# Attention probabilities split in two halves, gate blocks moved to the front of the mixing stage, and its filler work, cache loads and late weight splits put in other places

## The chip, the cores and the metric

The kernel runs on eight cores of one Trainium2 chip, all with the same program. The metric is device time in microseconds of the slowest core. The engines are named as in the profile: PE (TensorE), DVE (VectorE), ACT (ScalarE), POOL (GpSimd) and SP (SyncE, which issues most DMAs). Each engine takes its instructions in the order in which they are written, and the engines meet only through semaphores.

## The reference, cut to what matters

One layer: half-step feed-forward, a mixer of two branches, half-step feed-forward, each with RMS norm and modulation. The mixer is what the change touches:

```python
xr, gr, q, k, v, fl, ga, gb = jnp.split(h @ p['w_in'], IN_SPLITS, axis=-1)
xc, new_buf = causal_conv(xr, conv_buf, p['conv_w'], p['conv_b'])
y_rnn, h_last = rg_lru(xc, h0, ...)             # the recurrent branch
a_out = jax.nn.gelu(gr) * y_rnn
logf = jax.nn.log_sigmoid(fl + p['b_fgt'])
att = attend(q, k, v, logf)                     # 16 heads of 64, softmax, decay from cumsum(logf)
z = jax.nn.sigmoid(ga) * (a_out @ p['w_br_rnn']) + jax.nn.sigmoid(gb) * (att @ p['w_br_att'])
x = x + (1 + mod[:, 5][:, None, :]) * (z @ p['w_out'])
```

There are 1024 prompt rows of width 1024 (attention is causal over them) and 8 sample sequences of 16 rows, each with a key and value cache of 1024 rows.

## The kernel before, in words

Each core owns 128 prompt rows and one sample sequence; what needs the whole context (recurrence, keys, values) is computed by each core for itself. Matmuls are done in three products of rounded halves (`mm3`, L457 to L459: hi by hi, lo by hi, hi by lo), so each 1 MB block of weights (`w_raw`, loaded by SP in `load_w`) is split before use: ACT copies it into `w_hi` (`split_w_hi`, L423), and DVE or POOL subtracts to get `w_lo` (`split_w_lo`, L432). `LO_ENGINE` says which of the two, block by block: POOL up to block B_P2+3, DVE from B_P2+4 on. `LOAD_AT` and `SPLIT_AT` (L131 to L148) work out, from ring slots and the order of work, ahead of which item of the list a block is loaded and split.

The first part of the mixer (`P1_BLOCKS`, L50) makes xr, gr, k and q in four column groups; in its course DVE runs the recurrence (`recur`, eight times, from `proj_vector`), whose last operation multiplies by the gelu of gr made by ACT. The second stage is a list of items, `MIX` (L57 to L69), which every engine walks through in the same order, each doing its own share of an item:

- `("v", i, m)`: values of column group i for the m-th tile of rows, stored to DRAM (`v_st`). 36 items.
- `("rs", kind, n)`: PE's products of a row block with the core's sample rows; from the second of a pair on, DVE sums them (`sum_samples`, `s_sum`).
- `("ga", n)`, `("gb", n)`: a gate block for the prompt rows; at the odd ones ACT takes the sigmoid of rows and samples (`gate_scalar`). `("brr", n)`: a block of the recurrent branch's output.
- `("prep", t)`: queries of heads.
- `("step", h)`: a pipeline over the 16 heads. PE does the values of head h-2 (`head_values`, L1639), the transposes of the probabilities of head h-1 (`head_turn`, L1625), and the scores of head h (L1615 to L1617). ACT copies the transposed probabilities out of PSUM, rounded (`pT_hi`, L1672), takes the exponential of the scores (L1677) and rounds keys for later heads. DVE scales the output of head h-2 (`o_rows`, L1699 to L1705), takes the row minimum of the (negated) scores (`stat`, L1709), and then makes the rest `pT_lo` (L1712). On even steps from 4 on, a finished pair of heads is transposed and split (`att_hi`, `att_lo`, L1717).
- `("scores", g)`, `("turn", g)`, `("values", g)`, `("out_s", g)`: attention of the sample rows over the caches; `("bra", n)`: output blocks of the attention branch.

v, row blocks and sample sums stand between the steps, up to step 8; steps 8 to 17 follow each other with nothing between them. SP loads keys, queries and values for later heads in `step_sync`, and in steps 8 to 11 (`mix_sync`) also the sample decay `fs` and the first half of the caches (`load_cache_k`, `load_cache_v`). Behind the list, `late_scalar` and `late_vector` (L1997, L2021) finish the output blocks and the norm, and split the first blocks of the second feed-forward part (B_FFN2 and on).

Of the kernel before, what the change touches and what calls it, by code (L numbers as in the profile page):

```python
# [49 lines left out]
P1_BLOCKS = [(kind, i) for i in range(4) for kind in ("xr", "gr", "k", "q")]  # L50


def v_jobs(i, first, end):
# [4 lines left out]
    v_jobs(0, 0, 2) + [("rs", "ga", 0)] + v_jobs(0, 2, 3) + [("ga", 0)] + v_jobs(0, 3, 4) + [("rs", "ga", 1)] + v_jobs(0, 4, 6) +  # L58
    [("ga", 1)] + v_jobs(0, 6, 7) + [("rs", "ga", 2)] + v_jobs(0, 7, 9) + [("ga", 2), ("prep", 0)] +
    v_jobs(1, 0, 1) + [("rs", "ga", 3)] + v_jobs(1, 1, 2) + [("prep", 1)] + v_jobs(1, 2, 3) + [("ga", 3)] + v_jobs(1, 3, 4) +  # L60
    [("rs", "brr", 0)] + v_jobs(1, 4, 5) + [("prep", 2)] + v_jobs(1, 5, 6) + [("brr", 0)] + v_jobs(1, 6, 7) +
    [("rs", "brr", 1), ("prep", 3)] + v_jobs(1, 7, 9) + [("step", 0), ("brr", 1)] +
    v_jobs(2, 0, 1) + [("rs", "brr", 2)] + v_jobs(2, 1, 2) + [("step", 1)] + v_jobs(2, 2, 3) + [("brr", 2), ("step", 2)] +
    v_jobs(2, 3, 4) + [("rs", "brr", 3)] + v_jobs(2, 4, 6) + [("step", 3), ("brr", 3)] + v_jobs(2, 6, 7) + [("rs", "gb", 0)] +
    v_jobs(2, 7, 9) + [("step", 4), ("gb", 0)] +
    v_jobs(3, 0, 1) + [("rs", "gb", 1)] + v_jobs(3, 1, 2) + [("step", 5)] + v_jobs(3, 2, 3) + [("gb", 1)] + v_jobs(3, 3, 4) +
    [("rs", "gb", 2), ("step", 6)] + v_jobs(3, 4, 6) + [("gb", 2)] + v_jobs(3, 6, 7) + [("rs", "gb", 3), ("step", 7)] +
    v_jobs(3, 7, 9) + [("gb", 3)] + [("step", h) for h in range(8, 18)] +
    [("scores", 0), ("step", 18), ("bra", 0), ("turn", 0), ("bra", 1), ("scores", 1), ("values", 0), ("bra", 2),  # L69
     ("out_s", 0), ("turn", 1), ("bra", 3), ("values", 1), ("zturn", 0), ("out_s", 1)])  # L70
# [2333 lines left out]
```

## Time and profile before

| what | value |
|---|---|
| median of 3 runs | 1635.04 us (1634.28 to 1717.43) |
| profiled execution | 1632.23 us |
| its span, slowest core (3) | 1630.3 us |
| spans of the eight cores | 1619.6 to 1630.3 us |
| mean granted clock of the cores | 0.95 to 0.96 |
| PE busy | 1487.6 us (91%) |
| DVE busy | 947.9 us (58%) |
| ACT busy | 586.1 us (36%) |
| POOL busy | 448.0 us (27%) |

The median stands beside a run at 1634.28, so two of the three lie within 0.8 us. The profile is one execution of its own, on the slowest of its cores. Busy time counts each engine alone, and they overlap; "granted clock" is the share of full speed (2.4 GHz) that PE was given. In a timeline row the bracket holds the idle time of that engine ahead of the instruction, and what released it. The start of the second stage lies at about 1139 us of the span, the late part at about 1423 to 1500, the second feed-forward part behind it.

### The profile page before, as it was taken

What the parts mean: (1) busy time and instruction counts of PE and PEld (TensorE: products, weight loads), DVE (VectorE), ACT (ScalarE), POOL (GpSimd) and SP (SyncE); (2) the same over time, 40 slices, a digit from 0 to 9 for tenths busy, and PEclk for the clock granted to TensorE, in tenths of its full rate; (3) what the DMA queues carried; (4) which work ended last, traced back from release to release, by engine and by line L of the source; (5) the groups of instructions that cost most, each with busy time, mean ns of one, the idle gap of its engine ahead of it and who ended that gap; (6) DMA issues with size and microseconds to landing.
All of it is one profiled execution on the core that took longest, in us unless ns stands there. A gap on an engine that the chain in (4) does not pass through costs nothing. (4 is left out here: it accounts for less than half of the span.)

```text
span 1630.3 us, 24304 instructions; the slowest of 8 cores (1619.6 to 1630.3 us)
## 1 busy us (share of the span) xinstructions
PE 1487.6 (91%) x10213; PEld 1388.4 (85%) x10213; DVE 947.9 (58%) x1410; ACT 586.1 (36%) x838; POOL 448.0 (27%) x210
## 2 busy tenths in 40 slices
PE   1497999999999999999998899998999997797997
PEld 1297999999999999999996899998888886576775
DVE  5976467664666647542237665875345454447664
ACT  3441311111111111111126557457245454236654
POOL 3453332332323323323233422522421112000000
PEclk9697999999999999999999999999899997598999
DMA  8623224142232422311000322222468677454772
GB/s 244 225 64 118 104 78 145 62 156 104 78 129 78 155 103 79 130 52 43 36 27 4 103 97 88 96 96 81 121 206 239 182 194 229 152 178 176 270 269 84
DMA packets 65998, 206.94 MB, mean 127 GB/s; under 512 B 5984, under 2 KB 31344, under 8 KB 52192
## 3 DMA queue, kind: packets, MB, share of 16 engines
q1 hardware_dynamic: 63488, 200.45, 37.1%
q10 hardware_dynamic: 2400, 4.93, 0.8%
q8 instruction: 81, 1.33, 0.3%
q14 instruction: 29, 0.24, 0.0%
HBM read 190.30 MB, written 15.05 MB: 126 GB/s over the span
## 5 line engine op out<-in xcount | busy, mean ns | idle before, releaser
L457 PE MATMUL psum<-acts,w_hi 128*128 128x348 f32 (+1 forms) x1440 | 467.1, 324 | 25.5 <-DVE acts L706 24.0
L458 PE MATMUL psum<-acts,w_hi 128*128 128x348 f32 (+1 forms) x1440 | 465.4, 323 | 0.0
L459 PE MATMUL psum<-acts,w_lo 128*128 128x348 f32 (+1 forms) x1440 | 462.6, 321 | 0.0
L432 POOL TENSOR_TENSOR w_lo<-w_raw,w_hi 128x2048 fp32r<-128x2048 f32 x53 | 248.0, 4678 | 401.6 <-ACT w_hi L423 401.6
L423 ACT ACTIVATE w_hi<-w_raw 128x2048 fp32r<-128x2048 f32 x106 | 202.4, 1912 | 296.8 <-PE psum L459 190.8
L457 PEld LDWEIGHTS psum<-acts,w_hi 128*128 128x128 f32 x1440 | 272.0, 189 | 30.2 <-issue 25.3
L573 DVE CUSTOM_DVE_ANT_0 ada_junk<-ada_w,c_rep 128x1024 f32<-128x1024 f32 x168 | 279.0, 1661 | 26.6 <-DMA b_ada<-in_b_ada 12.4
L458 PEld LDWEIGHTS psum<-acts,w_hi 128*128 128x128 f32 x1440 | 271.7, 189 | 1.1 <-issue 0.2
L459 PEld LDWEIGHTS psum<-acts,w_lo 128*128 128x128 f32 x1440 | 271.9, 189 | 0.0
L820 DVE SCALAR_TENSOR_TENSOR x<-psum,mods,x 128x328 f32<-128x328 f32 (+1 forms) x352 | 160.6, 485 | 77.0 <-PE psum L459 76.8
L457 PE MATMUL psum<-u_hi,w_hi 128*128 128x348 f32 (+1 forms) x528 | 173.7, 329 | 12.9 <-POOL u_lo L816 7.2
L432 DVE TENSOR_TENSOR w_lo<-w_raw,w_hi 128x2048 fp32r<-128x2048 f32 x53 | 122.6, 2320 | 97.2 <-ACT w_hi L423 97.2
L805 DVE TENSOR_TENSOR gu<-psum,gu 128x348 f32<-128x348 f32 (+1 forms) x66 | 34.2, 518 | 243.7 <-PE psum L459 163.1
L458 PE MATMUL psum<-u_lo,w_hi 128*128 128x348 f32 (+1 forms) x528 | 171.3, 325 | 0.0
L459 PE MATMUL psum<-u_hi,w_lo 128*128 128x348 f32 (+1 forms) x528 | 170.9, 324 | 0.0
L816 POOL TENSOR_TENSOR u_lo<-gu,u_hi 128x348 fp32r<-128x348 f32 (+1 forms) x66 | 81.7, 1237 | 276.8 <-ACT u_hi L798 276.8
L798 ACT ACTIVATE u_hi<-gu 128x348 fp32r<-128x348 f32 (+1 forms) x66 | 32.7, 496 | 280.3 <-DVE gu L805 280.3
L457 PEld LDWEIGHTS psum<-u_hi,w_hi 128*128 128x128 f32 x528 | 100.9, 191 | 14.8 <-issue 7.4
L457 PE MATMUL psum<-w_hi,acts 128*128 128x256 f32 (+2 forms) x320 | 98.8, 309 | 12.3 <-DVE v_st L1315 6.9
L458 PEld LDWEIGHTS psum<-u_lo,w_hi 128*128 128x128 f32 x528 | 101.3, 192 | 0.1
L459 PEld LDWEIGHTS psum<-u_hi,w_lo 128*128 128x128 f32 x528 | 100.9, 191 | 0.0
L458 PE MATMUL psum<-w_lo,acts 128*128 128x256 f32 (+2 forms) x320 | 96.6, 302 | 0.0
(305 smaller groups left out, 2084.4 us busy)
## 6 DMA issues: line engine op xcount, KB each, us to landing
w_raw<-in_w_blocks SPq DMA_DIRECT2D x106, 1024.0 KB, 7.0
ada_w<-in_w_ada SPq DMA_DIRECT2D x88, 512.0 KB, 4.3
v_ctx<-v_st SPq DMA_DIRECT2D x32, 256.0 KB, 3.4
kf<-k_ctx SPq DMA_DIRECT2D x32, 256.0 KB, 7.3
vs<-v_ctx SPq DMA_DIRECT2D x16, 512.0 KB, 7.2
k_ctx<-st ACTq DMA_DIRECT2D x8, 512.0 KB, 2.7
kc<-in_cache_k SPq DMA_DIRECT2D x4, 1024.0 KB, 7.8
vc<-in_cache_v SPq DMA_DIRECT2D x4, 1024.0 KB, 7.5
```

What stands on the lines that cost most here:

```text
L423: eng.activation(w_hi[m][:], w_raw[n][:], ACT.Copy).then_inc(sem("w_hi_done"), 1)
L432: eng.tensor_tensor(w_lo[m][:], w_raw[n][:], w_hi[m][:].bitcast(F32), ALU.subtract).then_inc(sem(f"w_lo_{name}"), 1)
L457: eng.matmul(out, w[0], act[0], start=first, stop=False)
L458: eng.matmul(out, w[0], act[1], start=False, stop=False)
L459: return eng.matmul(out, w[1], act[0], start=False, stop=last)
L573: eng.tensor_tensor_reduce(ada_junk[:], ada_w[n % ADA_RING][:], c_rep[:, s, :], 1.0, 0.0, ALU.mult, ALU.add, mods[:, n // KT, n % KT, s:s ...
L798: eng.activation(ffn_u(t, c)[0], ffn_gu(n, c), ACT.Copy).then_inc(sem("u_hi0"), 1)
L805: eng.tensor_tensor(ffn_gu(n, c), up_bank(n, 1)[:, 0:ffn_width(c)], ffn_gu(n, c), ALU.mult).then_inc(sem("u_done0"), 1)
L816: eng.tensor_tensor(lo, ffn_gu(n, c), hi.bitcast(F32), ALU.subtract).then_inc(sem("u_lo0"), 1)
L820: last = eng.scalar_tensor_tensor(xt[:, d, at], bank[:, local], mods[:, gate, d, s:s + 1], xt[:, d, at], ALU.mult, ALU.add)
```

## The change

- In the last group of the first part, k comes before gr.
- `MIX` begins with ga: sums and block of ga 0 ahead of the first v item, and all four ga blocks within the first nine v items. One sum (`sums_both`) makes the samples of both ga pairs, and the sample gates are items of their own (`gs`).
- gb blocks, their sums and the last v items stand between steps 4 and 12: there is filler ahead of every step up to 10 and of step 12. Steps 10 and 11, and 12 to 17, follow each other directly.
- The first two blocks of the second stage (B_P2, B_P2+1) get their `w_lo` on DVE in place of POOL, behind recur 6 and recur 7.
- `head_turn`, `pT_hi`, `pT_lo` and `head_values` work in two halves of four key tiles each, with a semaphore count for each half. DVE's order in a step is: o, first half of `pT_lo`, minimum, second half.
- `fs` and the first caches are fetched at steps 12 to 15, block B_LATE+2 (bra 2) from step 14.
- ACT does its part of step 18 before that of the first sample scores.
- In the late part, block B_FFN2+1 is split earlier, block B_FFN2+2 later.

```diff
-P1_BLOCKS = [(kind, i) for i in range(4) for kind in ("xr", "gr", "k", "q")]
+P1_BLOCKS = [(kind, i) for i in range(4) for kind in (("xr", "gr", "k", "q") if i < 3 else ("xr", "k", "gr", "q"))]
...
-    v_jobs(0, 0, 2) + [("rs", "ga", 0)] + v_jobs(0, 2, 3) + [("ga", 0)] + v_jobs(0, 3, 4) + [("rs", "ga", 1)] + v_jobs(0, 4, 6) +
-    [("ga", 1)] + v_jobs(0, 6, 7) + [("rs", "ga", 2)] + v_jobs(0, 7, 9) + [("ga", 2), ("prep", 0)] +
-    v_jobs(1, 0, 1) + [("rs", "ga", 3)] + v_jobs(1, 1, 2) + [("prep", 1)] + v_jobs(1, 2, 3) + [("ga", 3)] + v_jobs(1, 3, 4) +
-    [("rs", "brr", 0)] + v_jobs(1, 4, 5) + [("prep", 2)] + v_jobs(1, 5, 6) + [("brr", 0)] + v_jobs(1, 6, 7) +
+    [("rs", "ga", 0), ("ga", 0)] + v_jobs(0, 0, 2) + [("rs", "ga", 1), ("ga", 1), ("rs", "ga", 2)] + v_jobs(0, 2, 3) + [("ga", 2)] +
+    v_jobs(0, 3, 5) + [("rs", "ga", 3)] + v_jobs(0, 5, 6) + [("prep", 0)] + v_jobs(0, 6, 8) + [("ga", 3), ("gs", 0), ("gs", 1)] +
+    v_jobs(0, 8, 9) + v_jobs(1, 0, 1) + [("prep", 1)] + v_jobs(1, 1, 3) +
+    [("rs", "brr", 0)] + v_jobs(1, 3, 4) + [("prep", 2)] + v_jobs(1, 4, 6) + [("brr", 0)] + v_jobs(1, 6, 7) +
     [("rs", "brr", 1), ("prep", 3)] + v_jobs(1, 7, 9) + [("step", 0), ("brr", 1)] +
     v_jobs(2, 0, 1) + [("rs", "brr", 2)] + v_jobs(2, 1, 2) + [("step", 1)] + v_jobs(2, 2, 3) + [("brr", 2), ("step", 2)] +
-    v_jobs(2, 3, 4) + [("rs", "brr", 3)] + v_jobs(2, 4, 6) + [("step", 3), ("brr", 3)] + v_jobs(2, 6, 7) + [("rs", "gb", 0)] +
-    v_jobs(2, 7, 9) + [("step", 4), ("gb", 0)] +
-    v_jobs(3, 0, 1) + [("rs", "gb", 1)] + v_jobs(3, 1, 2) + [("step", 5)] + v_jobs(3, 2, 3) + [("gb", 1)] + v_jobs(3, 3, 4) +
-    [("rs", "gb", 2), ("step", 6)] + v_jobs(3, 4, 6) + [("gb", 2)] + v_jobs(3, 6, 7) + [("rs", "gb", 3), ("step", 7)] +
-    v_jobs(3, 7, 9) + [("gb", 3)] + [("step", h) for h in range(8, 18)] +
+    v_jobs(2, 3, 4) + [("rs", "brr", 3)] + v_jobs(2, 4, 6) + [("step", 3), ("brr", 3)] + v_jobs(2, 6, 9) + [("step", 4)] +
+    v_jobs(3, 0, 2) + [("rs", "gb", 0), ("step", 5)] + v_jobs(3, 2, 4) + [("step", 6), ("gb", 0), ("rs", "gb", 1)] + v_jobs(3, 4, 5) +
+    [("step", 7)] + v_jobs(3, 5, 7) + [("step", 8), ("gb", 1), ("rs", "gb", 2)] + v_jobs(3, 7, 8) + [("step", 9)] + v_jobs(3, 8, 9) +
+    [("gb", 2), ("rs", "gb", 3), ("step", 10), ("step", 11), ("gb", 3)] + [("step", h) for h in range(12, 18)] +
     [("scores", 0), ("step", 18), ("bra", 0), ("turn", 0), ("bra", 1), ("scores", 1), ("values", 0), ("bra", 2),
      ("out_s", 0), ("turn", 1), ("bra", 3), ("values", 1), ("zturn", 0), ("out_s", 1)])
 MIX_AT = {item: n for n, item in enumerate(MIX)}
+MIX_SCALAR = list(MIX)
+MIX_SCALAR[MIX_AT["scores", 0]], MIX_SCALAR[MIX_AT["step", 18]] = ("step", 18), ("scores", 0)
...
-        LOAD_AT[_b] = max(LOAD_AT[_b], MIX_AT["step", 12])
+        LOAD_AT[_b] = max(LOAD_AT[_b], MIX_AT["step", 14])
...
+    if _b == B_P2 + 2:
+        SPLIT_AT[_b] = 0
...
-LO_ENGINE = ["vector" if b >= B_P2 + 4 else "gpsimd" for b in range(N_BLOCKS)]
+LO_ENGINE = ["vector" if b >= B_P2 + 4 or b in (B_P2, B_P2 + 1) else "gpsimd" for b in range(N_BLOCKS)]
...
             recur(2 * i)
+            if i == 3:
+                split_w_lo(eng, B_P2, "vector")
             recur(2 * i + 1)
+        split_w_lo(eng, B_P2 + 1, "vector")
...
     def head_turn(eng, h):
         eng.wait_ge(sem("pa_exp"), h + 1)
-        if h:
-            eng.wait_ge(sem("pa_pl"), h)
-        for kb in range(KT):
-            last = eng.transpose(psum[:, 1024 + 128 * kb:1024 + 128 * kb + 128], pr[:, 128 * kb:128 * kb + 128], ident[:])
-        last.then_inc(sem("pa_t"), 1)
+        for half in range(2):
+            if h:
+                eng.wait_ge(sem("pa_pl"), 2 * h - 1 + half)
+            for kb in range(4 * half, 4 * half + 4):
+                last = eng.transpose(psum[:, 1024 + 128 * kb:1024 + 128 * kb + 128], pr[:, 128 * kb:128 * kb + 128], ident[:])
+            last.then_inc(sem("pa_t"), 1)
...
-        for half, probs in enumerate((pT_hi, pT_lo)):
-            for kb in range(KT):
-                last = eng.matmul(pv_bank, probs[:, kb, :], vs[n][:, kb, :],
-                                  start=(half == 0 and kb == 0), stop=(half == 1 and kb == KT - 1))
+        for half in range(2):
+            eng.wait_ge(sem("pa_pl"), 2 * h + 1 + half)
+            for probs in (pT_hi, pT_lo):
+                for kb in range(4 * half, 4 * half + 4):
+                    last = eng.matmul(pv_bank, probs[:, kb, :], vs[n][:, kb, :], start=(kb == 0 and probs is pT_hi),
+                                      stop=(kb == KT - 1 and probs is pT_lo))
         last.then_inc(sem("pa_pv"), 1)
...
-            eng.wait_ge(sem("pa_t"), h)
-            if h >= 2:
-                eng.wait_ge(sem("pa_pv"), h - 1)
-            eng.activation(pT_hi[:], psum[:, 1024:2048].rearrange("p (k n) -> p k n", k=KT), ACT.Copy).then_inc(sem("pa_ph"), 1)
+            for half in range(2):
+                eng.wait_ge(sem("pa_t"), 2 * h - 1 + half)
+                if h >= 2:
+                    eng.wait_ge(sem("pa_pv"), h - 1)
+                eng.activation(pT_hi[:, 4 * half:4 * half + 4, :], ps[2 + half].rearrange("p (k n) -> p k n", k=4),
+                               ACT.Copy).then_inc(sem("pa_ph"), 1)
...
+        def rest_of_half(half):
+            if 1 <= h < H + 1:
+                eng.wait_ge(sem("pa_ph"), 2 * h - 1 + half)
+                eng.tensor_tensor(pT_lo[:, 4 * half:4 * half + 4, :], ps[2 + half].rearrange("p (k n) -> p k n", k=4),
+                                  pT_hi[:, 4 * half:4 * half + 4, :].bitcast(F32), ALU.subtract).then_inc(sem("pa_pl"), 1)
+
+        rest_of_half(0)
         if h < H:
             eng.wait_ge(sem("pa_s"), h + 1)
             eng.tensor_reduce(stat[:, 8 + h:9 + h], psum[:, 0:1024], AX.X, ALU.min).then_inc(sem("pa_mn"), 1)
-        if 1 <= h < H + 1:
-            eng.wait_ge(sem("pa_ph"), h)
-            eng.tensor_tensor(pT_lo[:], psum[:, 1024:2048].rearrange("p (k n) -> p k n", k=KT),
-                              pT_hi[:].bitcast(F32), ALU.subtract).then_inc(sem("pa_pl"), 1)
+        rest_of_half(1)
...
-                if item[1] == 8:
+                if item[1] == 12:
                     acts_free(eng)
                     eng.dma_start(fs_f, fs_dram).then_inc(sem("fs_loaded"), 16)
-                if item[1] in (8, 9):
-                    load_cache_k(eng, 0, item[1] - 8)
-                if item[1] in (10, 11):
-                    load_cache_v(eng, 0, item[1] - 10)
+                if item[1] in (12, 13):
+                    load_cache_k(eng, 0, item[1] - 12)
+                if item[1] in (14, 15):
+                    load_cache_v(eng, 0, item[1] - 14)
...
+            elif item == ("rs", "ga", 3):
+                sums_both(eng, s_sum[:], "ga", 2)
+            elif kind == "rs" and item[2] % 2 and item[1] != "ga":
                 sum_samples(eng, *item[1:])
...
-        split_w_hi(eng, B_FFN2)
+        split_w_hi(eng, B_FFN2 + 1)
         out_scalar(eng, 1)
         sqrt_table(eng, 2)
-        split_w_hi(eng, B_FFN2 + 2)
         for k in range(KT):
             eng.wait_ge(sem("x_mixed"), k + 1)
             eng.activation(sq2[:, k, :], x_own[:, k, :], ACT.Square).then_inc(sem("sq_ready2"), 1)
         norm_root(eng, 2, 0)
         h_hi(eng, 2, 0)
-
-    def sums_both(eng, dst, kind):
+        split_w_hi(eng, B_FFN2 + 2)
...
             if j == 0:
+                split_w_lo(eng, B_FFN2 + 1, "vector")
```

## Rows read from the trace of the kernel before

**Rows 1.** Windows, core 3: time, busy by engine, PE clock, DMA share, GB/s.

```profile
1275.00:1336.00 61.00, 57.47 (x468) 52.45 (x467) 28.82 (x43) 30.78 (x42) 9.58 (x4) 0.94 0.70 188
...
1336.00:1423.00 87.00, 62.92 (x309) 53.43 (x308) 38.39 (x66) 34.63 (x52) 14.11 (x6) 0.69 0.60 187
```

**Rows 2.** Lines, 1275 to 1423: busy us, mean ns; idle before, releasers.

```profile
L1639 PE MATMUL psum<-vs,pT_hi 128*128 128x128 f32 x104 | 18.3, 331 | 24.6 <-DVE pT_lo L1712 21.3 <-DVE s_sum L1436 3.4
...
L1712 DVE TENSOR_TENSOR pT_lo<-psum,pT_hi 128x1024 fp32r<-128x1024 f32 x13 | 15.8, 1215 | 0.1
...
L432 DVE TENSOR_TENSOR w_lo<-w_raw,w_hi 128x2048 fp32r<-128x2048 f32 x6 | 14.2, 2374 | 14.6 <-ACT w_hi L423 14.6
...
L423 ACT ACTIVATE w_hi<-w_raw 128x2048 fp32r<-128x2048 f32 x7 | 13.2, 1905 | 2.5 <-PE psum L459 2.5
...
L1705 DVE SCALAR_TENSOR_TENSOR o_rows<-psum,stat,o_tmp 128x64 f32<-128x64 f32 x14 | 4.0, 284 | 0.5
...
L1750 PE MATMUL psum<-kc,qd 128*32 128x512 f32 x16 | 3.9, 1062 | 0.0
...
L1443 ACT ACT_TABLE_LOAD x2 | 2.6, 1283 | 0.0
```

**Rows 3.** Timeline of PE, step 2: start, duration, instruction; [idle before, releaser].

```profile
1257.20 1.00 PE L1639 MATMUL psum<-vs,pT_hi 128*128 128x128 f32 x8
...
1258.93 1.06 PE L1625 MATMUL psum<-ident,pr 128*128 128x128 f32 x8
...
1259.75 0.48 PE L1615 MATMUL psum<-k_hi,q_both 128*128 128x512 f32 x1
...
1260.82 0.45 PE L457 MATMUL psum<-w_hi,aout 128*128 128x512 f32 x1
...
1263.67 0.28 PE L457 MATMUL psum<-w_hi,acts 128*128 128x256 f32 x1
...
1266.60 1.08 PE L1423 MATMUL psum<-w_raw,h_s 128*32 128x128 f32 x32
```

**Rows 4.** Timeline of step 9, all engines.

```profile
1342.01 1.11 PE L1639 MATMUL psum<-vs,pT_hi 128*128 128x128 f32 x8 [2.33 <-DVE pT_lo L1712]
...
1345.94 1.23 DVE L1709 TENSOR_REDUCE stat<-psum 128x1 f32<-128x1024 f32 x1 [1.09 <-PE psum L1617]
...
1348.35 0.69 PE L1639 MATMUL psum<-vs,pT_hi 128*128 128x128 f32 x2 [2.45 <-DVE pT_lo L1712]
```

**Rows 5.** Windows: two stretches that begin with an idle PE.

```profile
1288.00:1300.00 12.00, 11.00 (x59) 10.42 (x60) 4.70 (x10) 4.20 (x6) 1.08 (x1) 0.72 0.83 229
...
1348.00:1357.00 9.00, 7.01 (x30) 6.53 (x30) 2.74 (x6) 2.83 (x5) 2.35 (x1) 0.63 1.02 284
```

**Rows 6.** Timeline: two operations on 128x512 out of PSUM.

```profile
1263.87 0.69 DVE L1452 TENSOR_TENSOR ga_rows<-psum,ga_rows 128x512 f32<-128x512 f32 x1 [0.49 <-PE psum L459]
...
1448.02 0.60 ACT L1835 ACTIVATE z<-psum 128x512 fp32r<-128x512 f32 x1 [4.53 <-PE psum L1830]
```

**Rows 7.** Timeline: the recurrent tail and the start of the second stage.

```profile
1125.50 1.24 DVE L1232 TENSOR_TENSOR it<-it,xc 128x1040 f32<-128x1040 f32 x1 [10.38 <-ACT xpad L1128]
...
1132.15 0.30 DVE L1250 TENSOR_TENSOR gl<-gl,xc 128x144 f32<-128x144 f32 x1
...
1138.54 1.24 DVE L1232 TENSOR_TENSOR it<-it,xc 128x1040 f32<-128x1040 f32 x1 [6.08 <-ACT xpad L1128]
...
1138.95 0.55 PE L457 MATMUL psum<-w_hi,acts 128*128 128x256 f32 x1 [5.22 <-ACT own_tmp L1072]
...
1150.61 0.58 PE L457 MATMUL psum<-w_hi,acts 128*128 128x256 f32 x1 [2.89 <-DVE v_st L1315]
...
1193.41 0.39 PE L457 MATMUL psum<-w_hi,acts 128*128 128x256 f32 x1 [2.29 <-DVE v_st L1315]
```

**Rows 8.** Timeline of PE: the first bra block and a late block.

```profile
1422.93 0.77 PE L457 MATMUL psum<-w_hi,att 128*128 128x512 f32 x1 [2.79 <-DVE att L1717]
...
1487.67 0.66 PE L457 MATMUL psum<-w_hi,h 128*128 128x512 f32 x1 [1.81 <-DVE w_lo L432]
```

More of the change, by code:

```diff
@@ L1339, in rows_bank @@
         return ps[ROWS_BANK - 1] if kind == "out" and n >= 2 else ps[ROWS_BANK]
-    GATE_MOVED = {"ga": 0, "gb": 4}
+    GATE_MOVED = {("ga", 0): (1, 3), ("ga", 1): (2, 4), ("gb", 0): (5, 6), ("gb", 1): (7, 8)}
     MIXED = {"brr": 0, "bra": 4, "zs": 8}
@@ L1346, in wait_gates @@
     def wait_gates(eng, kind, j):
-        eng.wait_ge(sem("gates_moved"), GATE_MOVED[kind] + 2 * j + 1)
+        eng.wait_ge(sem("gates_moved"), GATE_MOVED[kind, j][0])
     def wait_sample_gates(eng, kind, j):
-        eng.wait_ge(sem("gates_moved"), GATE_MOVED[kind] + 2 * j + 2)
+        eng.wait_ge(sem("gates_moved"), GATE_MOVED[kind, j][1])
     def wait_mixed(eng, kind, j):
@@ L1393, in sums_at @@
     def sums_at(kind, n):
-        return 512 * SUM_BANK + (256 * (n // 2) if kind in ("bra", "out") else 256) + 128 * (n % 2)
+        return 512 * SUM_BANK + (256 * (n // 2) if kind in ("ga", "bra", "out") else 256) + 128 * (n % 2)
     def rows_samples(eng, kind, n, values_before):
@@ L1402, in rows_samples @@
             eng.wait_ge(sem(f"w_loaded{slot}"), 16 * (use + 1))
-            if half == 0 and pair:
+            if half == 0 and kind != "ga":
                 eng.wait_ge(sem("rows_ssum"), pair)
@@ L1439, in gate_scalar, with sample_gate_scalar @@
     def gate_scalar(eng, kind, n):
-        j, rows, samples = n // 2, ga_rows if kind == "ga" else gb_rows, ga_s if kind == "ga" else gb_s
+        j, rows = n // 2, ga_rows if kind == "ga" else gb_rows
         eng.wait_ge(sem("rows_full"), ROW_BLOCKS.index(block_of(kind, n)) + 1)
         eng.activation(rows[:, 512 * j:512 * j + 512], ps[ROWS_BANK], ACT.Sigmoid).then_inc(sem("gates_moved"), 1)
-        eng.wait_ge(sem("rows_ssum"), rows_pair(kind, n) + 1)
-        eng.activation(samples[:, j, :], s_sum[:, j, :], ACT.Sigmoid).then_inc(sem("gates_moved"), 1)
+        if kind == "gb":
+            sample_gate_scalar(eng, kind, j)
+    def sample_gate_scalar(eng, kind, j):
+        eng.wait_ge(sem("rows_ssum"), rows_pair(kind, 2 * j) + 1)
+        eng.activation((ga_s if kind == "ga" else gb_s)[:, j, :], s_sum[:, j, :], ACT.Sigmoid).then_inc(sem("gates_moved"), 1)
     def brr_vector(eng, n):
@@ L1631, in head_values @@
         n = h % 2
-        eng.wait_ge(sem("pa_pl"), h + 1)
         eng.wait_ge(sem(f"v_loaded{n}"), 16 * (h // 2 + 1))
@@ L1675, in step_scalar @@
             if h:
-                eng.wait_ge(sem("pa_t"), h)
+                eng.wait_ge(sem("pa_t"), 2 * h)
             eng.activation(pr[:], psum[:, 0:1024], ACT.Exp, bias=stat[:, 8 + h:9 + h], scale=-1.0,
@@ L1739, in sample_scores @@
             eng.wait_ge(sem("pa_exp"), H)
-            eng.wait_ge(sem("pa_pl"), H)
+            eng.wait_ge(sem("pa_pl"), 2 * H)
         else:
@@ L1897, in mix_scalar @@
     def mix_scalar(eng):
-        for at, item in enumerate(MIX):
+        for at, item in enumerate(MIX_SCALAR):
             kind = item[0]
@@ L1903, in mix_scalar @@
                 gate_scalar(eng, *item)
+            elif kind == "gs":
+                sample_gate_scalar(eng, "ga", item[1])
             elif kind == "prep":
@@ L1935, in mix_vector @@
                 v_vector(eng, *item[1:])
-            elif kind == "rs" and item[2] % 2:
+            elif item == ("rs", "ga", 3):
+                sums_both(eng, s_sum[:], "ga", 2)
+            elif kind == "rs" and item[2] % 2 and item[1] != "ga":
                 sum_samples(eng, *item[1:])
@@ L2013, in late_scalar, with sums_both @@
         h_hi(eng, 2, 0)
-    def sums_both(eng, dst, kind):
+        split_w_hi(eng, B_FFN2 + 2)
+    def sums_both(eng, dst, kind, pairs=1):
         eng.wait_ge(sem("rows_sampled"), ROW_BLOCKS.index(block_of(kind, 3)) + 1)
         eng.tensor_reduce(dst, psum[:, 512 * SUM_BANK:512 * SUM_BANK + 512].rearrange("p (j w c) -> p j c w", j=2, w=2), AX.X,
-                          ALU.add).then_inc(sem("rows_ssum"), 1)
+                          ALU.add).then_inc(sem("rows_ssum"), pairs)
     def late_vector(eng):
```

## The prediction, made before the changed kernel was run

> **What bounds the kernel now.** I read the spans and clocks of the cores first: the profiled core (3) ends last and no die lags, so its trace speaks for the kernel. The page's busy shares say that TensorE (PE) is the bound over the whole span, so the question is only where PE does not run, or runs slowly. The 40 slices show its granted clock drop around 1140 and, far deeper, in 1340 to 1430. The change touches nothing before 1125. The windows of that region show two different stretches [rows 1]. Up to 1336 PE is busy 57.47 of 61 us at a granted clock of 0.94. In the next 87 us it is busy only 62.92, and at 0.69: a mean of the two levels, so more than half of this stretch ran at 1.2 instead of 2.4 GHz. DMA moves the same 187 GB/s in both, so it isn't what differs. The lines of the same time say who holds PE [rows 2]: 24.6 us of idle stand before `head_values` (L1639), 21.3 of it released by `pT_lo` on DVE (L1712).
>
> Why it waits is seen in a step that nothing fills, step 9 [rows 4]. Transposes and scores follow the values; at 1345.94 DVE begins the row minimum (1.23), then `pT_lo` (1.21 [rows 2]), and only then PE resumes, at 1348.35, 2.45 late. One such step lasts 1348.35 - 1342.01 = 6.34 us, of which 3.9 are PE's. Each gap is paid twice: the stretch behind it has a clock of 0.63, where one behind another kind of gap has 0.72 [rows 5].
>
> PE's prices at full clock come from step 2, which is filled [rows 3]: values 1.73 (1257.20 to 1258.93), transposes 0.82, scores 1.07, a 512-column row block 2.85, a v tile 2.93 (1263.67 to 1266.60), sample sums about 1.0. From the transposes of step 4 (1275.09) to bra 0 (1422.93), 147.8 us, the kernel does 13 transposes and 13 values (104 matmuls each), 12 scores, 9 v tiles, 4 gb blocks, 3 sample sums and the sample scores (3.9 [rows 2]): 33.2 + 12.8 + 26.4 + 11.4 + 3.0 + 3.9, with pair turns 91.3 us. PE was busy 120.4 in the two windows, so the low clock cost 29 and the idle time 27.6.
>
> **Part by part.**
>
> *Start (P1 order, ga first, two `w_lo` on DVE).* Before, PE starts at 1138.95 and stops 2.89 us for v_st at 1150.61 and 2.29 at 1193.41 [rows 7]. Now rs ga 0 and ga 0 (3.9 us of work, at the low clock about 6) come first and end near 1145; v(0,0) then waits for `w_lo` of block B_P2+1, which stands on DVE behind recur 7. recur 6 itself runs 6.95 (1125.50 to 1132.45 [rows 7]); it can't finish before the gelu of `gr` 3, which stands later on ACT now and moves to about 1138.9 (my estimate: before, recur 7 got its input at 1138.54 [rows 7]). Then 2.37 [rows 2] + 6.95 + 2.37: v(0,0) starts near 1150.6. By then the old order had done 7.0 us of work, the new 3.9; the later wait of 2.29 and the 2.89 go, for one of 5.4. I take 0. Below: -4, if gelu isn't late. Above: +6, if recur 7 is as slow as it was beside POOL (it ran to about 1150, 11.7 us). The load of ga 1 now waits on SP for rs ga 0 and DVE's split; its block is due some 6 us after v(0,0), so I cost it at nothing, with the +6 as what it costs without that cover. POOL loses two splits; only k_rest stands behind them there, far ahead of its use.
>
> *Fill spread over steps 0 to 11.* rs gb 0 moves behind step 4 (-1.0 before, +1.0 after). Work from step 4 to bra 0 becomes 92.3. Unfilled are now 10 to 11 and 12 to 17 instead of 8 to 17.
>
> *Halves.* Same PE work, same bytes; each `pT_hi` and `pT_lo` becomes two of 128x512, about 0.60 and 0.69 [rows 6] against 1.21 [rows 2]; 16 heads add 0.15 us to DVE and some 0.2 to ACT each, hidden while PE is the bound. From the transposes of an unfilled step: hi 0 to 1.15; o (three small ones, about 0.8 with their waits; 0.28 for L1705 [rows 2]) to 0.9; lo 0 1.2 to 1.9; scores end 2.05; first half of values to 2.9; minimum 2.1 to 3.3; lo 1 to 3.95; second half of values to 4.85. So 4.85 instead of 6.34, a wait of 1.1 instead of 2.45.
>
> *What is late next: ACT and DVE, whose order is fixed.* gb splits now stand ahead of step 4, 7, 10 and 12, and bra 1 before step 12. `w_hi` 1.905, `w_lo` 2.37 [rows 2]. Behind the waiting split on DVE stand the step's o, lo 0, minimum and lo 1, and PE waits for these. Worked out as above, with the splits in their places: 2.7 at v(3,1) (att_lo of step 4 behind `w_lo` of gb 1), 2.3 before the values of step 7 (sums of the gb pair), 4.0 before those of step 10 (sums behind `w_lo` gb 3 and bra 0), 1.1 (step 11), 6.6 around step 12 (sigmoid 0.60 for gb 3 with its table load of 1.28 [rows 2], exp's load after it, `w_hi` and `w_lo` of bra 1), 2.3 (step 13), 1.1, 1.1, 2.9 (step 16, split of `fs`), 1.6 before bra 0. Sum 25.7, against 27.6: the gaps hardly shrink in sum, they are fewer and stand further apart. So the low clock costs less: I take 14 instead of 29 (6, if only the stretch behind step 12 falls; 22, if each gap pulls the clock down as now [rows 5]). 92.3 + 25.7 + 14 = 132.0; 147.8 before: -15.8, and -1.0 for rs gb 0: **-16.8**.
>
> In the row above the two table loads count 2 x 1.28, as the trace has them. The Trainium skill ("ScalarE: Activation LUTs", section "What ACT_TABLE_LOAD costs") says that a switch costs a drain of about 1.38 us beside the load of 1.283. The load agrees with the row [rows 2]; no row here shows the drain. By the page the sum would be 2.8 us higher, since the two switches stand on the path here; it speaks against putting gb 3 between steps 11 and 12.
>
> *Caches.* fs, kc and vc move from steps 8 to 11 to steps 12 to 15, bra 2 to step 14. On SP they stand behind the values of steps 12 to 15; scores 0 needs kc some 20 us later. Cost 0; the price without cover is rival B.
>
> *bra 0 and late.* bra 0 waits 2.79 for att (L1717) [rows 8]; min and att_lo remain 1.6 of it (in the sum); the clock behind gains 1. `w_lo` of block B_FFN2+1 was 1.81 late [rows 8], and now is split during j = 0; -1.8, and Square no longer queues behind a split of B_FFN2+2: -0.7. Cover for that split now: PE still has the first FFN2 block to run (about 3 us); without it +1.9.
>
> **Sum:** 0 - 16.8 - 1.0 - 2.5 = -20.3. The profiled execution took 1632.23 (its span 1630.3): 1611.9. The median of the runs shown, 1635.04, is 2.8 above it: 1614.7.
>
> **Rivals.** The forecast (F) by its own ends: -4 to -8 for gelu and clock, +8 for the clock, +6 for the start: 1606 to 1624.
>
> *A, the clock stays up.* With the gaps apart and short, the head stage mostly runs at 2.4 GHz: low clock 4 instead of 14, the stalls at 12 and 10 half as long (-5): about 1600 (1592 to 1604). For it: 0.94 in the filled stretch with gaps of 2.3 [rows 1]. Against it: 0.72 behind one single gap there [rows 5]. The Trainium skill ("TensorE: Matmul & The Clock Gate", Part 1) says that there are two levels, and which holds follows from how busy the engine has lately been; by it, shorter gaps may not lower the clock at all.
>
> *C, halving buys nothing.* The steps are set by the queues of ACT and DVE and not by the chain that is halved: each half then waits for the splits ahead of it, and the low clock stays at 29 less what fewer unfilled steps give (3): -3 and -2.5, about 1629 (1624 to 1636). For it: 14.2 us of `w_lo` and 13.2 of `w_hi` in this window [rows 2]. Against it: in step 9 nothing is ahead of DVE [rows 4].
>
> *B, the caches become the bound (the other side).* 7 MB (kc 2, vc 2, bra 2's block 1, values 2) now fall into about 33 us from step 12 to scores 0. At 187 GB/s [rows 1] this takes 37: +4, hidden by the order (vc is not due). It decides when the rate falls to 130 GB/s (54 us, +21): then the gain is gone, about 1640 (1636 to 1650). Against it: 284 GB/s in 1348 to 1357 [rows 5].
>
> **How the numbers follow.** F 0.50, A 0.22, C 0.20, B 0.06, worse 0.02. The forecast is F: 1615. From A's middle, 1598 (half of A's 0.22 below, 0.09), to C's end, 1636 (B and worse above, 0.08): 0.82 within 1598 to 1636; F alone 1606 to 1624. Two per cent, about what a measurement of this kernel can tell from no change, is 32.7 us: faster is below 1602.3, most of A and a little of F: 0.20. Slower, above 1667.7: 0.02. Same: 0.78.
>
> **What would show it.** Right: v(0,0) starts near 1150.6 after a wait of about 5; PE's wait before L1639 falls from 24.6 to under 15 and is released by the half `pT_lo`; an unfilled step lasts about 4.85; clock from step 4 to bra 0 well above 0.8; the longest stall is at step 12 behind `w_lo`. Wrong: a clock as low as now (C), DMA as releaser of scores 0 (B), v(0,0) later than 1156.

## The result and the profile after

The changed kernel takes 1617.3 us (median of 16 runs) where the one before takes 1636.9 in the same session: a ratio of 0.988 (95% interval 0.986 to 0.990). Forecast were 1615 and a range of 1598 to 1636. Its profiled execution took 1617.58, with a span of 1615.8 on core 7. In some executions, of either kernel, some of the cores run at a lower granted clock and the time is some per cent longer; the ratios, and the medians of the experiments below, leave these out (the change then takes 1616.7).

Which core ends last changes from execution to execution, so I compare stages by their mean over the eight cores of the profiled execution. The marks are instructions of PE in the timelines: its first product of the second stage, the scores of step 0, the transposes in step 4, the first product of bra 0, the first turned rows of the last feed-forward part (`u_rows`), and the end of PE's last product. The stage from step 4 to bra 0 is called the head stage below.

| stage, us (mean of 8 cores) | before | after | forecast of the difference |
|---|---|---|---|
| start of second stage to step 0 | 80.4 | 83.8 | 0 |
| step 0 to step 4 | 53.6 | 52.5 | -1.0 |
| step 4 to bra 0 | 147.6 | 127.4 | -15.8 |
| bra 0 to `u_rows` | 75.2 | 71.8 | -3.5 |
| `u_rows` to the end | 124.4 | 125.5 | 0 |

The stages sum to -20.1, where -20.3 was forecast, but by misses of opposite sign: 3.4 worse at the start, 1.2 worse from bra 0 on, 4.4 better in the head stage. That the total came out so near is luck. The change and the seven kernels below that share its start give 83.1 to 84.0 for the first stage, so half a microsecond is its noise; for the stage from step 0 to step 4 it is larger (52.2 to 55.1 over all).

The two windows of the head stage and the lines in it, on core 7 after the change; they answer to [rows 1, 2]:

```profile
1278.00:1338.00 60.00, 55.34 (x483) 51.50 (x483) 30.42 (x54) 29.78 (x52) 11.90 (x5) 0.97 0.67 176
1338.00:1406.00 68.00, 52.49 (x333) 43.05 (x331) 37.94 (x68) 34.44 (x53) 11.85 (x5) 0.82 0.78 237
```

```profile
L1651 PE MATMUL psum<-vs,pT_hi 128*128 128x128 f32 x108 | 18.6, 299 | 16.7 <-DVE pT_lo L1724 10.8 <-DVE s_sum L1442 5.9
```

PE's clock in the second window is 0.82 where it was 0.69, and the window is 68 us where it was 87; DMA moves 237 GB/s instead of 187. The wait of PE before the values fell from 24.6 to 16.7, where I had said under 15; 10.8 of it is released by the half `pT_lo`, 5.9 by the sample sums (`s_sum`).

The waits of PE, in its timeline on core 7; they answer to [rows 4, 7, 8]:

```profile
1150.24 0.58 PE L460 MATMUL psum<-w_hi,acts 128*128 128x256 f32 x1 [5.53 <-DVE w_lo L435]
...
1194.22 0.55 PE L460 MATMUL psum<-w_hi,acts 128*128 128x256 f32 x1 [3.54 <-DVE v_st L1321]
...
1314.27 0.30 PE L1651 MATMUL psum<-vs,pT_hi 128*128 128x128 f32 x1 [2.48 <-DVE s_sum L1442]
...
1348.14 0.66 PE L1651 MATMUL psum<-vs,pT_hi 128*128 128x128 f32 x2 [3.42 <-DVE s_sum L1442]
...
1371.42 0.45 PE L1651 MATMUL psum<-vs,pT_hi 128*128 128x128 f32 x1 [5.04 <-DVE pT_lo L1724]
...
1387.71 0.30 PE L1636 MATMUL psum<-ident,pr 128*128 128x128 f32 x1
...
1391.66 0.33 PE L1651 MATMUL psum<-vs,pT_hi 128*128 128x128 f32 x1 [0.74 <-DVE pT_lo L1724]
...
1392.61 0.30 PE L1636 MATMUL psum<-ident,pr 128*128 128x128 f32 x1
...
1405.99 0.77 PE L460 MATMUL psum<-w_hi,att 128*128 128x512 f32 x1 [1.25 <-DVE att L1735]
...
1456.16 0.33 PE L2006 MATMUL psum<-ident,outs_rows 128*128 128x128 f32 x1 [2.53 <-DVE outs_rows L2040]
...
1480.43 0.57 PE L2116 MATMUL psum<-ident,u_rows 128*128 128x128 f32 x2 [2.19 <-DVE u_rows_s L2235]
```

An unfilled step without a split ahead lasts 1392.61 - 1387.71 = 4.90 us. v(0,0) starts at 1150.24 after 5.53. The two long waits of the head stage stand before the values of steps 10 (3.42) and 13 (5.04). What fills the second, on ACT and DVE:

```profile
1362.69 1.05 ACT L1605 ACTIVATE k_hi<-kf 128x1024 fp32r<-128x1024 f32 x1
1363.75 1.28 ACT L1449 ACT_TABLE_LOAD   x1
...
1365.05 0.60 ACT L1449 ACTIVATE gb_rows<-psum 128x512 f32<-128x512 f32 x1
...
1365.74 1.90 ACT L426 ACTIVATE w_hi<-w_raw 128x2048 fp32r<-128x2048 f32 x1
...
1367.54 1.07 ACT L1685 ACTIVATE pT_hi<-psum 128x512 fp32r<-128x512 f32 x2
1367.67 2.29 DVE L435 TENSOR_TENSOR w_lo<-w_raw,w_hi 128x2048 fp32r<-128x2048 f32 x1 [5.53 <-ACT w_hi L426]
...
1368.63 1.28 ACT L1691 ACT_TABLE_LOAD   x1
...
1370.60 0.68 DVE L1724 TENSOR_TENSOR pT_lo<-psum,pT_hi 128x512 fp32r<-128x512 f32 x1
```

Sigmoid with its table, `w_hi` of bra 1, then `w_lo` on DVE, then the first half of `pT_lo`: the chain that I had at step 12. The values of step 13 are the first that wait for it.

### The profile page after: what moved, and what is told of

Read it like the earlier page. It is cut to its first block and busy times, and to the rows that moved or that the text cites. A ratio compares the mean times of both kernels' runs of the same rounds, so it can differ in the third digit from the quotient of the medians.

```text
span 1615.8 us, 24350 instructions; the slowest of 8 cores (1598.1 to 1615.8 us)
## 1 busy us (share of the span) xinstructions
PE 1473.8 (91%) x10213; PEld 1374.9 (85%) x10213; DVE 942.8 (58%) x1427; ACT 585.1 (36%) x854; POOL 438.6 (27%) x208
## 5 line engine op out<-in xcount | busy, mean ns | idle before, releaser
L435 POOL TENSOR_TENSOR w_lo<-w_raw,w_hi 128x2048 fp32r<-128x2048 f32 x51 | 239.6, 4699 | 376.6 <-ACT w_hi L426 376.6
L435 DVE TENSOR_TENSOR w_lo<-w_raw,w_hi 128x2048 fp32r<-128x2048 f32 x55 | 127.6, 2323 | 93.7 <-ACT w_hi L426 93.6
```

The lines of the kernel that those rows point to most:

```text
L435: eng.tensor_tensor(w_lo[m][:], w_raw[n][:], w_hi[m][:].bitcast(F32), ALU.subtract).then_inc(sem(f"w_lo_{name}"), 1)
```

## The experiments

All times of a stage are means over the cores of the one profiled execution, as in the table; where kernels share the code of the head stage, these means lie within 1 us (127.2 to 128.1). Ratios are against the kernel before, on the same chip.

**Is the gain the halves?** The changed kernel with whole probabilities (`head_turn`, `head_values`, `step_scalar`, `step_vector` and the sample scores' wait from the kernel before):

```diff
-        for half in range(2):
-            eng.wait_ge(sem("pa_pl"), 2 * h + 1 + half)
-            for probs in (pT_hi, pT_lo):
-                for kb in range(4 * half, 4 * half + 4):
+        eng.wait_ge(sem("pa_pl"), h + 1)
+        for half, probs in enumerate((pT_hi, pT_lo)):
+            for kb in range(KT):
...
-        rest_of_half(0)
```

> The changed kernel (1617.3) with the probabilities whole again: one copy, one rest and one block of values per head; order, fill, splits and caches stay as changed. My theory: the unfilled steps 11 and 13 to 17 go back from 4.9 to 6.3 us (+8), and the clock behind them falls to the low level again (+3 to +8): 1627 to 1634, with PE's wait before the values of an unfilled step at about 2.4 instead of 0.7 to 1.0. Rival (halving buys nothing, the steps are set by the splits queued on ACT and DVE): 1616 to 1620.

Measured: 1630.2, ratio 0.998 (0.997 to 0.999); 143.1 us from step 4 to bra 0 in place of 127.4. Of the 20 us that this stage had gained, 16 go with the halves. That halving buys nothing (rival C) is out. And the halves alone, put into the kernel before:

> The kernel before (1636.9) with the halves alone; order, fill, splits and caches as before. My theory: ten unfilled steps in a row, each 1.4 us shorter, and a clock that is less often low: 1614 to 1624, that is, most of the gain of the change. Rival one (the gain is the spread fill): 1632 to 1637. Rival two (the two parts need each other, as ten halved steps in a row still keep the clock low): 1624 to 1630.

Measured: 1628.6, ratio 0.996 (0.994 to 0.998); 140.1 us. My theory missed; the time lies in the range of rival two (the parts need each other), but for another reason than the clock that it names, as the lines of PE from step 4 to bra 0 and the DMA issues behind 1336 show (core 6):

```profile
L1641 PE MATMUL psum<-vs,pT_hi 128*128 128x128 f32 x105 | 20.8, 330 | 22.8 <-DMA vs<-v_ctx 10.3 <-DVE pT_lo L1714 8.8 <-DVE s_sum L1436 3.6
```

```profile
vs<-v_ctx SPq DMA_DIRECT2D x8, 512.0 KB, 6.7
w_raw<-in_w_blocks SPq DMA_DIRECT2D x4, 1024.0 KB, 10.1
kc<-in_cache_k SPq DMA_DIRECT2D x2, 1024.0 KB, 8.6
kf<-k_ctx SPq DMA_DIRECT2D x8, 256.0 KB, 10.0
vc<-in_cache_v SPq DMA_DIRECT2D x2, 1024.0 KB, 14.4
```

The wait for `pT_lo` fell to 8.8 (21.3 before), but 10.3 us of waits for the loads of values (`vs`) took its place, on every core (9.6 to 11.5). A 512 KB load of values took 6.7 us from issue to landing, against 4.2 in the kernel before. In steps 8 to 11 SP issues keys, queries and values of later heads and the caches too; the last keys are fetched in step 12.

**Does the move of the caches make room?** The same old fill in the changed kernel, once with the caches at the old steps (all of this diff) and once at the new (its first two lines, with the rest of that list):

```diff
-    [("gb", 2), ("rs", "gb", 3), ("step", 10), ("step", 11), ("gb", 3)] + [("step", h) for h in range(12, 18)] +
+    v_jobs(3, 7, 9) + [("gb", 3)] + [("step", h) for h in range(8, 18)] +
...
-                if item[1] == 12:
+                if item[1] == 8:
```

> The changed kernel with the fill as before (steps 8 to 17 follow each other) and the caches at steps 8 to 11 as before, bra 2 from step 12; halves, start and late part stay as changed. In the halves-alone run the steps got shorter at first, and then PE waited 0.9 to 3.3 us per step for the loads of values (vs from v_ctx), beside the cache loads. Theory DMA (faster steps run into the caches): the same here, 147.6 us from step 4 to bra 0 become about 140, total 1626 to 1632. Rival clock (ten short gaps in a row keep the clock low whatever the DMA does): also 1626 to 1632; the next kernel tells the two apart.

> The changed kernel with the fill as before and nothing else undone: ten halved steps in a row, caches at steps 12 to 15. Theory DMA: steps 8 to 11 now run without the caches at about 4.9 us, waits for vs move behind step 12, and from step 4 to bra 0 it takes 132 to 136 us: 1620 to 1626. Rival clock: as with the caches at 8 to 11, within 2 us of that run, 1626 to 1632.

Measured: 1627.8, ratio 0.994 (0.992 to 0.996) and 139.6 us with the caches at 8 to 11; 1616.5, ratio 0.988 (0.985 to 0.991) and 126.8 us with them at 12 to 15. The rival (clock) is out: the same ten halved steps in a row take 12.8 us less, more than the theory asked for. The decay `fs`, the caches and bra 2 were always moved together, so which of these loads matters most isn't shown. The lines of PE in the head stage, first kernel (core 0), then second (core 2):

```profile
L1652 PE MATMUL psum<-vs,pT_hi 128*128 128x128 f32 x104 | 20.5, 329 | 26.8 <-DMA vs<-v_ctx 14.3 <-DVE pT_lo L1725 8.8 <-DVE s_sum L1443 3.6
```

```profile
L1652 PE MATMUL psum<-vs,pT_hi 128*128 128x128 f32 x108 | 19.5, 309 | 15.2 <-DMA vs<-v_ctx 8.1 <-DVE s_sum L1443 3.6 <-DVE pT_lo L1725 3.5
```

And the second says more: with the old fill the head stage is as short as in the changed kernel (126.8 against 127.4, the latter with 1.0 us more work in it). Beside the halves and the moved caches the spread fill gives nothing in time.

**The two parts that are left, by themselves**, in the kernel before: the caches alone (diff), then the caches and the halves.

```diff
-                if item[1] == 8:
+                if item[1] == 12:
...
-        LOAD_AT[_b] = max(LOAD_AT[_b], MIX_AT["step", 12])
+        LOAD_AT[_b] = max(LOAD_AT[_b], MIX_AT["step", 14])
```

> The kernel before with the caches at steps 12 to 15 and bra 2 from step 14, nothing else. Theory (whole probabilities take 6.3 us or more per step, in which the loads of values always land in time; the caches only matter to faster steps): 145 to 149 us from step 4 to bra 0, 1632 to 1637. Rival (the move of the caches is the gain, and halving adds little): 1618 to 1626.

> The kernel before with two of the change's parts: the halves, and the caches at steps 12 to 15 with bra 2 from step 14. Start, fill and late part as before. Halves with the caches at 8 to 11 gave 140.1 us from step 4 to bra 0, halves and new caches with the old fill 126.8. Theory (these two parts are the gain of the head stage, and the spread fill gives nothing): 125 to 128 us there (91.3 of it work), 1612 to 1617 in all, as low as the whole change or lower, since the start costs nothing here. Rival (the new start or the late part is needed for it): 1620 to 1630.

Measured: caches alone 1635.9, ratio 0.9995 (0.998 to 1.001), 149.0 us; both 1622.5, ratio 0.990 (0.987 to 0.994), 129.2 us. With these the head stage (step 4 to bra 0, old fill, old start) stands in a square:

| | caches at 8 to 11 | caches at 12 to 15 |
|---|---|---|
| whole probabilities | 147.6 | 149.0 |
| halves | 140.1 | 129.2 |

The total of both missed its 1612 to 1617 and lies in the rival's range (the new start or the late part is needed for it). Against the change it loses 1.8 us in the head stage, 3.1 behind bra 0, where the late part is the old one (below), and 2.5 from step 0 to step 4, where the noise is as large, and it wins 2.7 at the start. Most of the 1.8 is the wait before bra 0: it is 2.79 on every core where ACT does the sample scores ahead of step 18, and 1.25 where the order is turned round, in all kernels here. That edit was not run by itself.

**The start.** The order of the first items, gr before k and POOL's splits as before, the rest as changed:

```diff
-    [("rs", "ga", 0), ("ga", 0)] + v_jobs(0, 0, 2) + ...
+    v_jobs(0, 0, 2) + [("rs", "ga", 0)] + v_jobs(0, 2, 3) + [("ga", 0)] + ... + [("ga", 3), ("gs", 0), ("gs", 1)] + ...
...
-                split_w_lo(eng, B_P2, "vector")
...
-        split_w_lo(eng, B_P2 + 1, "vector")
```

> The changed kernel with the start of the second stage as before: v items first, gate blocks ga later, gr before k in the last group, the first two rests of weights on POOL. From the start of the second stage to step 0 the changed kernel takes 3.4 us more than the one before (mean of the eight cores, 83.8 against 80.4). My theory: this is the price of moving ga first and the two rests to DVE, and it comes back: 1612 to 1615. Rival (ga first pays elsewhere, since gate values and sums are ready earlier and nothing else moved): 1617 to 1622, with the loss turning up behind step 0.

Measured: 1612.3, ratio 0.987 (0.984 to 0.989). The totals can't tell this from the change, the stage can: 79.7 us to step 0 against 83.8, and no stage behind it is longer by more than its noise. Over all kernels here this stage takes 79.7 to 81.0 with the old start (six) and 83.1 to 84.0 with the new (eight), so the new start costs 3 to 4 us. Which of its edits does, was not tried.

**The late part** as before, the rest as changed:

```diff
-        split_w_hi(eng, B_FFN2 + 1)
+        split_w_hi(eng, B_FFN2)
         out_scalar(eng, 1)
         sqrt_table(eng, 2)
+        split_w_hi(eng, B_FFN2 + 2)
...
-                split_w_lo(eng, B_FFN2 + 1, "vector")
```

> The changed kernel with its late part as before: the split of the second block of the last feed-forward part (B_FFN2+1) behind the table load again, the next one ahead of Square. Means over the cores: from bra 0 to the first turned feed-forward rows it now takes 71.7 us where it took 75.2, and behind that 125.5 where it took 124.4. Theory (the late edits move a wait: 1.8 us before the second block has gone, 2.2 us before the turned rows and 2.5 before the sample rows have come; the gain up to there is the higher clock behind bra 0): 1616 to 1619. Rival (the edits carry the 2.4 us): 1619 to 1621.

Measured: 1618.8, ratio 0.988 (0.985 to 0.991), no difference in the total that could be told. By stages: bra 0 to `u_rows` 75.2 against 71.8, then 124.4 against 125.5. The edits are worth 2.3 us, the rival's size, and 1.1 of their 3.4 is given back in the last feed-forward part. The waits there are the same (0.8 to 0.9 us in the mean); PE's clock isn't. The 4 us behind the turned rows, in the kernel before (core 3) and after (core 7):

```profile
1497.30:1501.30 4.00, 4.00 (x43) 3.19 (x47) 0.42 (x1) 1.14 (x3) 0.00 (x0) 1.00 1.03 334
```

```profile
1480.50:1484.50 4.00, 4.00 (x13) 3.24 (x14) 0.42 (x1) 2.16 (x3) 0.00 (x0) 0.57 0.83 289
```

With the old late part the clock there is 1.00 on all eight cores, with the new one 0.57 to 0.67 on five of them (0.76 in the mean), behind a wait for the turned rows that grew from 1.05 to 2.68 us. That the one makes the other fits the size, but no run separates it.

**What is left: the longest wait.** The `w_lo` of bra 1 on POOL, behind the last key rest; then vc later as well (the last four lines):

```diff
-LO_ENGINE = ["vector" if b >= B_P2 + 4 or b in (B_P2, B_P2 + 1) else "gpsimd" for b in range(N_BLOCKS)]
+LO_ENGINE = ["vector" if b >= B_P2 + 4 and b != B_LATE + 1 or b in (B_P2, B_P2 + 1) else "gpsimd" for b in range(N_BLOCKS)]
+                if item[1] == 13:
+                    split_w_lo(eng, B_LATE + 1)
...
-                if item[1] in (14, 15):
-                    load_cache_v(eng, 0, item[1] - 14)
+                if item[1] in (16, 17):
+                    load_cache_v(eng, 0, item[1] - 16)
```

> The changed kernel with the rest (w_lo) of block bra 1 on POOL, behind the last key rest, instead of on DVE ahead of step 12. The longest stall of the changed kernel, 5.0 us before the values at step 13, has this 2.3 us operation in the middle of its chain. My theory: the stall falls to about 2.7 and the low clock behind it is shorter: 1609 to 1614. Rival one (ACT sets it: sigmoid, two table loads and w_hi stand ahead of pT_hi and exp): 1616 to 1618. Rival two (an operation on POOL slows DVE's beside it, as at the start of the second stage): 1618 to 1622.

> As the run with the rest of bra 1 on POOL, and the first half of the value cache (vc) fetched at steps 16 and 17 instead of 14 and 15. There the stall at step 13 fell from 5.0 to 2.6 us as I had said, and the total did not: steps 16 and 17 waited 0.9 and 2.3 us for vs. Theory (the value loads of the last heads queue behind kc, vc and bra 2; with vc behind them the gain comes through): 1609 to 1613 and no wait for vs. Rival (the rate is the bound, not the order; the wait moves to the scores of the samples or to values 0): 1614 to 1618.

Measured: 1613.1, ratio 0.988 (0.985 to 0.991), 126.6 us; 1617.5, ratio 0.988 (0.985 to 0.991), 125.2 us. Two waits of the first, in PE's timeline (core 0):

```profile
1365.43 0.44 PE L1651 MATMUL psum<-vs,pT_hi 128*128 128x128 f32 x1 [2.63 <-DVE pT_lo L1724]
...
1390.10 0.33 PE L1651 MATMUL psum<-vs,pT_hi 128*128 128x128 f32 x1 [2.29 <-DMA vs<-v_ctx]
```

The wait fell from 5.04 to 2.63 as forecast. The first total stands in my theory's range, but it is the middle one of three (1612.9, 1613.1, 1619.3), and its ratio is that of the change: it decides nothing. The stage does: it is 0.8 us shorter (126.6 against 127.4) where the theory asked for 3 or more, for a reason none of the three had, as steps 16 and 17 then waited for `vs` (3.2 us of such waits in the head stage, mean of the cores; none in the change). With vc behind the values these waits halve (1.6) but do not go, as the second theory had it: on core 1 one of 4.78 stands before the values of step 13. The stage is 2 us shorter than in the change (125.2), which is below what these totals can tell.

**The clock.** The waits kept, but PE kept busy in the two long ones with transposes that nobody reads:

```diff
+        if h in (10, 13):
+            ring_tensor_wait(eng, ("step", h + h % 2))
+            for _ in range(30 if h == 10 else 46):
+                eng.transpose(ring_bank(("step", h + h % 2))[:, 256:384], ident[:], ident[:])
         if 2 <= h < H + 2:
             head_values(eng, h - 2, pairs_before)
```

> The changed kernel with transposes of the identity that nobody reads, in the two long waits of PE: 30 (about 3 us) before the values of step 10, 46 (about 4.6 us) before those of step 13. No wait is taken away. Theory (the low clock follows the two long waits, and the low clock, not the waits, is most of what is left): the granted clock stays up behind both, the 15.5 us that the low clock costs from step 4 to bra 0 fall to under 6: 1606 to 1611. Rival one (each short wait of 0.7 to 1.0 us keeps the clock low by itself): 1615 to 1618. Rival two (the steps that get faster wait for DMA instead): 1612 to 1615, with waits for vs.

Measured: 1609.0, ratio 0.985 (0.981 to 0.989); 123.2 us from step 4 to bra 0. The stretches behind the two waits, in the changed kernel (core 7) and then here (core 6); the clock is the figure behind POOL's:

```profile
1348.00:1357.00 9.00, 7.90 (x40) 7.51 (x40) 3.25 (x6) 2.00 (x3) 0.00 (x0) 0.65 0.59 164
1371.00:1386.00 15.00, 13.47 (x67) 12.51 (x67) 9.08 (x18) 7.46 (x13) 4.71 (x2) 0.66 1.02 328
```

```profile
1349.00:1358.00 9.00, 8.25 (x66) 7.50 (x64) 5.30 (x13) 4.04 (x9) 0.00 (x0) 1.00 0.65 199
1370.00:1385.00 15.00, 12.18 (x80) 10.92 (x79) 9.77 (x21) 8.60 (x16) 4.72 (x2) 0.89 0.95 303
```

On all eight cores the clock is 0.62 to 0.66 behind the first wait in the change and 1.00 here, and 0.66 to 0.75 against 0.89 to 1.00 behind the second. PE does more work, waits for the same things, and the stage is 4 us shorter. Its low clock costs 123.2 - 92.3 - 12.4 (waits) - 8.7 (the transposes, 3.50 and 5.19) = 9.8 us instead of 15.5, not under 6 as I had said. Behind the waits of 0.6 to 0.8 us after the filled ones the clock stays mostly up. Some 4 of the 9.8 stand in one place: in the last 8 us before bra 0, behind a wait of 2.14 that was not filled, the clock is 0.50 to 0.52 on all cores, as in the change (0.50 to 0.56). By the totals alone change and run can't be told apart (their ratios are 0.986 to 0.990 and 0.981 to 0.989).

**All of it together:** old start, bra 1 on POOL, vc at 16 and 17, transposes (30 and 24) in the two waits.

> The changed kernel with the start as before, the rest of bra 1 on POOL, vc at steps 16 and 17, and unread transposes in the waits before the values of steps 10 (30) and 13 (24). Theory, adding what each gave on its own: -3.3 (start), about -2 (bra 1 and vc, from step 4 to bra 0), -4 to -6 (clock): 1604 to 1609, from step 4 to bra 0 117 to 122 us. Rival (each of them ends at the same next wait, so they don't add): 1609 to 1613.

Measured: 1609.5, ratio 0.983 (0.980 to 0.986), the lowest ratio of all. 80.4 us to step 0, 123.2 from step 4 to bra 0. Start and clock add up; bra 1 and vc add nothing (123.2 without them too), as waits for `vs` come back: 3.3 us in the mean, on core 7 one of 4.31. The total is the rival's, by half a microsecond. Against the change the two stages are 7.5 us shorter; the intervals of the ratios still overlap at their ends (0.9856 to 0.9861).

## Why the prediction came out

**What bounds the kernel: right.** PE waits on the `pT_lo` chain, and pays again in clock: of the head stage's 20.2 us, 7.9 are waits (27.5 to 19.6 in the mean of the cores) and 13.3 the low clock (28.8 to 15.5), less 1.0 of work that moved in.

**Halves: right in the step, wrong in what it needs.** 4.85 us were forecast for an unfilled step and 4.90 measured. But I worked the step out with all loads in time. The square shows that this holds only once the caches are moved: the halves gain 7.5 us with the caches at the old steps (147.6 to 140.1), 19.8 with them at the new (149.0 to 129.2).

**Caches: this step failed.** I put them at 0 because scores 0 needs them late, and took them for a risk (rival B). By themselves they are 0 (149.0 against 147.6); with the halves they are worth 10.9 (140.1 to 129.2). I asked what the moved load waits for, not what the shorter step would collide with at the old place. Rival B itself did not come in the change: behind step 12 there are no key loads left, 237 GB/s were reached, and no core waits for `vs`. With the old fill its kind of wait is there (8.1 us for `vs`), and still the stage is as short.

**Fill spread: this step failed too.** I let fewer unfilled steps carry the lower cost of the clock. With the old fill the stage is as short, by other terms: waits of 17.5 us (8.1 for `vs`) and a low clock of 126.8 - 91.3 - 17.5 = 18.0. With the spread no wait for `vs` is left and the clock costs 15.5, but the waits, now all on DVE, are 19.6 and the work is 1.0 more. (With whole probabilities the spread does help: 149.0 became 143.1 in the run with it, though the shorter wait before bra 0 is in that too.) The two long waits, 3.42 and 5.04, are made by the splits of gb 3, bra 0 and bra 1 that the spread puts ahead of steps.

**What is late next: right in kind and place, too long.** On core 7: 2.17 (forecast 2.7), 2.48 (2.3), 3.42 (4.0), 0.96 (1.1), 5.04 (6.6), 1.02 (2.3), 0.84 and 0.74 (1.1 each), 2.15 (2.9), 1.25 (1.6): 20.1 against 25.7; the mean over the cores is 19.6. The low clock cost 127.4 - 92.3 - 19.6 = 15.5 where I took 14. So this stage's miss of 4.4 is the sum of waits: 6.1 less than forecast, against 1.5 more for the clock.

The sum counted the two table loads at 1.28 each, and this holds: `k_hi` ends at 1363.74, the load runs from 1363.75 to 1365.03, the sigmoid starts at 1365.05. The Trainium skill ("ScalarE: Activation LUTs", section "What ACT_TABLE_LOAD costs") adds a drain of about 1.38 us to a switch; no idle time stands around this load, so the measurement decides, and the drain was rightly left out. (Behind the second load, which ends at 1369.91, ACT waits 2.52 us for the row minimum, so that one can't show it.)

**Start: the term was mis-sized.** v(0,0) started when I said (1150.24 against 1150.6, 5.53 late). What failed is what goes in return: I had read waits of 2.89 and 2.29 on the one core of the profile, and the second stood on only four of the eight, so that the waits of this stage were 3.9 in the mean. After, they are 7.0, as smaller ones for `v_st` come instead (3.54 on core 7, at most 0.93 elsewhere). That is 3.1 of the 3.4; the rest is within the noise.

**Late: right in size, not in its parts.** The edits give 2.3 (199.6 to 197.3 us from bra 0 to the end) for 2.5. The largest part is the one I had put at 0.7, the squares that no longer queue behind a split (core 3 before, core 7 after):

```profile
1474.45 0.61 PE L635 MATMUL psum<-sq,ones 128*128 128x144 f32 x1 [3.70 <-ACT sq L2011]
```

```profile
1457.69 0.61 PE L638 MATMUL psum<-sq,ones 128*128 128x144 f32 x1 [1.09 <-ACT sq L2032]
```

That is 2.6 less, on every core. The wait of 1.81 is gone (1.26 in the mean of the cores). In return the waits before the sample rows and the turned rows grew, from 0.24 to 1.07 and from 1.05 to 2.68 in the mean. The higher clock behind bra 0 that I added (-1.0) did not come: with the old late part, bra 0 to `u_rows` takes 75.2, as before.

**Rival A** did not come, as the low clock cost 15.5 and not 4. Its mechanism is there: PE busy in the two long waits brings most of the clock back in the stretches behind them, and 5.7 of the 15.5 in all. The Trainium skill ("TensorE: Matmul & The Clock Gate", Part 1) says that the level follows from how busy the engine has been, and the two pairs of windows agree: 0.65 against 1.00 and 0.66 against 0.89.

## What to carry to other kernels

Before costing a shorter step, list what the queues must deliver in it at the new pace: a load that was always in time becomes the wait, and the transfer to move is the one that shares the queue with it. A part that gives nothing by itself can be what another part needs, so try such pairs as a square of four. And read a stage on all cores before taking a term from one.

## What was not expected

Work that nobody reads can shorten a kernel: 76 transposes, 8.7 us of PE's time in waits of the same length, took 4.2 us off the stage mean. By the two ratios (0.988 and 0.985) 5 us went off the total, but their intervals overlap, so it is the stage that shows it.
